# Latent attention of a two-layer diffusion backbone: denominators one position earlier, maxima spread out, and the row of maxima written by ScalarE

## The chip, the cores and the metric

The kernel runs on one core of one Trainium2 chip. The metric is the device time of one execution in microseconds. The engines are named as in the profile: PE is TensorE, DVE is VectorE, ACT is ScalarE, POOL is GpSimd, and SP issues most of the transfers. PEld is the loading of weights into PE.

## The reference

Two layers of attention and mixture of experts over 1024 latent tokens and 256 context tokens of width 1024. The second layer's attention is multi-head latent attention, and the change is in it alone:

```
c_q, c_kv, k_rope = split(h @ w_in)
q  = rms_norm(c_q)  @ w_uq            # 16 heads x (64 plain + 32 rotary)
kv = rms_norm(c_kv) @ w_ukv           # 16 heads x (64 plain keys + 64 values)
s  = einsum(q, k) * scale             # 1024 queries against 1280 keys
p  = softmax(s);  o = einsum(p, v)
```

## The kernel before

`stage_latent_attention` works in 16 steps. A step s is one pair of heads (p = s // 2) and one half of the queries (512 of them). Inside a step the keys go by in ten chunks of 128. PE's program is written out by hand as 20 positions in each step; position i works on chunk i // 2 of head i % 2 of the pair.

What PE does at a position stands in this order in the code:

- `chunk`: three matmuls that give the scores of 128 keys against 512 queries, in the bank `ps_b` of that head. ACT turns them into `probs` with an exponential (`exps`). An extra row of the operands subtracts the query's maximum, so a step's first chunk of each head needs that head's row (`row_ready`).
- `mix`: probabilities times values into `ps_o`, for both heads, at the positions of `MIX_AT` (and the last two chunks of the step before at positions 0 and 1).
- `denominators` of the step before, at `DENOM_AT`: ones times the sums `acc` of the probabilities into `ps_d`. DVE adds up the sums of head 0 (`add`), POOL those of head 1.
- `project_q` at positions 1 to 4: the queries of the next step, head 0 at positions 1 and 2, head 1 at positions 3 and 4. The semaphore `q_full` rises when a head's projection is complete, so at positions 2 and 4.
- `unit` at the positions of `UNIT_AT`: raw scores of 128 queries of the next step against all 1280 keys into `ps_a`. There is one `ps_a` and eight units in a step: unit (j, u) is queries 128u onward of head j. DVE reduces each unit to its maxima (`maximum`, 128x1280 to 128x1) before the next unit may write `ps_a`.
- `rows` at positions 13 and 19: the four columns of maxima of one head are transposed into the row `ps_m`, which is then negated into the extra row of `q_hi` (`row`). Before, DVE does this.

At position 6 the first unit of the next step waits for `q_turning` of both heads, because the rotation `turn` (three DVE instructions: `q_cos`, `q_sin`, `q_raw`) reads the projected queries out of the same `ps_a`.

DVE works through its own list in order. At the head of a step it is: last `add` of the step before; `turn` of head 0; `add(s, 1)`; `finish(s - 1)` (a reciprocal of `ps_d`, then `ps_o` times it into `outs`); `turn` of head 1; `add(s, 2)`. After that the maxima alternate with the adds, and in odd steps there are two instructions `rest_k` (the low part of the next pair's keys). After even steps PE projects the next pair's keys (`project_k`), and ACT copies and rounds them in the odd step that follows.

SP loads the projection weights of the next pair and stores `outs`. None of the instructions that the change moves issues a transfer.

Of the kernel before, what the change touches and what calls it, by code (L numbers as in the profile page):

```python
# [23 lines left out]
ACT = mybir.ActivationFunctionType  # L24
# [20 lines left out]
B_QD = B_NOPE + B_ROPE  # L45
# [988 lines left out]
def stage_latent_attention(nc, io, dr, const, cqT, ckvT, kT):  # L1034
# [3 lines left out]
    STEPS, CH, RING, POS = 16, NT_ALL, 6, 2 * NT_ALL  # L1038
    PAIRS = B_HEADS // 2
    KQ, KV = B_QR // P, B_KVR // P  # L1040
    UN, ADDS = 8, CH - 1
    UNIT_AT = {6: (0, 0), 8: (0, 1), 9: (0, 2), 11: (0, 3), 13: (1, 0), 14: (1, 1), 16: (1, 2), 18: (1, 3)}
    ROWS_AT = {13: 0, 19: 1}
    MIX_AT = {6: 0, **{2 * c + 5: c for c in range(1, 8)}}
    TAIL_AT = {0: 8, 1: 9}
    DENOM_AT = 3

    with Stage(nc, "mla") as st:
        wq, wk = st.sb("wq", [P, KQ, 2, P]), st.sb("wk", [P, KV, 2, B_NOPE])
# [30 lines left out]
        with nc.Block() as block:  # L1080
# [192 lines left out]
            @block.scalar  # L1273
            def _(act):
                for n in range(2):
                    for t in range(NT_ALL):
                        u = n * NT_ALL + t
                        act.wait_ge(v_full, u + 1)
                        nc.scalar.activation(v_all[:, t, n * HV:(n + 1) * HV, :], a_bank(u % 3).rearrange("p (h e) -> p h e", e=B_V),
                                             ACT.Copy).then_inc(v_read, 1)  # L1280

                def copy_k(p, n):
                    at, size = N_CUTS[n]
                    act.wait_ge(k_full, 3 * p + n + 1)
                    if p:
                        act.wait_ge(k_split, 2 * p)
                    for j in range(2):
                        nc.scalar.activation(kT[j][0:B_NOPE, at:at + size], a_bank(n)[j * B_NOPE:(j + 1) * B_NOPE, 0:size],
                                             ACT.Copy).then_inc(k_copied, 1)

                def round_k(p, j):
                    act.wait_ge(k_copied, 6 * p + 5 + j)
                    if p >= 2:
                        act.wait_ge(key_scored, 2 * POS * (p - 1))
                    nc.scalar.activation(k_hi[p % 2][j][0:B_QD, :], kT[j][0:B_QD, :], ACT.Copy).then_inc(k_rounded, 1)

                def copy_q(s, j):
                    act.wait_ge(q_full, 2 * s + j + 1)
                    if s:
                        act.wait_ge(q_split, 2 * s + j - 1)  # L1300
                    nc.scalar.activation(q_raw[j][0:B_NOPE, :], a_bank(j)[0:B_NOPE, :], ACT.Copy).then_inc(q_copied, 1)

                def round_q(s, j):
                    act.wait_ge(q_copied, 2 * s + j + 1)
                    act.wait_ge(q_turning, 3 * (2 * s + j + 1))
                    if s >= 2:
                        act.wait_ge(key_scored, POS * (s - 1))
                    nc.scalar.activation(q_hi[s % 2][j][0:B_QD, :], q_raw[j][0:B_QD, :], ACT.Copy).then_inc(q_rounded, 1)

                def exps(s, c, j):  # L1310
                    n = CH * s + c
                    act.wait_ge(key_scored, exp_at(s, c, j))
                    if n >= RING and j == 0:
                        act.wait_ge(mixed, n - RING + 1)
                        act.wait_ge(first_added, added_at(*divmod(n - RING, CH)))
                    if n >= RING and j == 1:
                        act.wait_ge(second_added, added_at(*divmod(n - RING, CH)))
                    if n < 4 and j == 0:
                        act.wait_ge(v_full, 2 * NT_ALL)
                    nc.scalar.activation(probs[:, n % RING, j, :], ps_b[j][:, :], ACT.Exp, scale=B_SCALE).then_inc(exp_done, 1)  # L1320

                for n in range(3):
                    copy_k(0, n)
                for j in range(2):
                    round_k(0, j)
                for j in range(2):
                    copy_q(0, j)
                for j in range(2):
                    round_q(0, j)
                for s in range(STEPS):  # L1330
                    nxt = s + 1 < STEPS
                    keys = s % 2 == 1 and nxt
                    for i in range(POS):
                        if keys and i < 3:
                            copy_k((s + 1) // 2, i)
                        exps(s, i // 2, i % 2)
                        if nxt and i in (2, 4):
                            copy_q(s + 1, i // 2 - 1)
                        if nxt and i in (4, 6):
                            round_q(s + 1, i // 2 - 2)  # L1340
                        if keys and i in (3, 5):
                            round_k((s + 1) // 2, i // 2 - 1)

            @block.vector
            def _(dve):
# [26 lines left out]
                        dve.wait_ge(row_full, 2 * s + j - 1)  # L1372
                    nc.vector.tensor_reduce(top[:, 4 * j + u:4 * j + u + 1], ps_a[:, 0:TALL], AX, ALU.max).then_inc(max_ready, 1)  # L1373

                def row(s, j):
                    dve.wait_ge(row_full, 2 * s + j + 1)
                    if s >= 2:
                        dve.wait_ge(key_scored, POS * (s - 1))
                    nc.vector.tensor_scalar(q_hi[s % 2][j][B_QD:B_QD + 1, :], ps_m[0:1, :], -1.0, None, ALU.mult).then_inc(row_ready, 1)

                def add(s, c):
                    here, sum_at = (CH * s + c) % RING, acc[s % 2][0]
                    dve.wait_ge(exp_done, exp_at(s, c, 0))
                    if c == 1:
                        if s >= 2:
                            dve.wait_ge(denom_full, s - 1)
                        nc.vector.tensor_tensor(sum_at[:, :], probs[:, here - 1 if here else RING - 1, 0, :], probs[:, here, 0, :], ALU.add).then_inc(first_added, 1)
                    else:
                        dve.wait_ge(first_added, ADDS * s + c - 1)
                        nc.vector.tensor_tensor(sum_at[:, :], sum_at[:, :], probs[:, here, 0, :], ALU.add).then_inc(first_added, 1)  # L1390

                def finish(s):
                    dve.wait_ge(denom_full, s + 1)
                    if s:
                        dve.wait_ge(out_done, s)
                    nc.vector.reciprocal(inv[:, :], ps_d[:, :]).then_inc(inv_ready, 1)
                    dve.wait_ge(inv_ready, s + 1)
                    dve.wait_ge(mixed, CH * (s + 1))
                    if s >= 2:
                        dve.wait_ge(stored[s % 2], 16 * (s // 2))  # L1400
                    nc.vector.tensor_tensor(outs[s % 2][:, :], ps_o[:, :], inv[:, :], ALU.mult).then_inc(out_done, 1)  # L1401
# [7 lines left out]
                for j in range(2):  # L1409
                    for u in range(4):  # L1410
                        maximum(0, j, u)
                    row(0, j)
                for s in range(STEPS):
                    z, nxt = s + 1, s + 1 < STEPS
                    keys = s % 2 == 1 and nxt
                    if s:
                        add(s - 1, 9)
                    if nxt:
                        turn(z, 0)
                    add(s, 1)  # L1420
                    if s:
                        finish(s - 1)
                    if nxt:
                        turn(z, 1)
                    add(s, 2)
                    if nxt:
                        rest_q(z, 0)
                        maximum(z, 0, 0)
                        rest_q(z, 1)
                    add(s, 3)  # L1430
                    if keys:
                        rest_k(z // 2, 0)
                    if nxt:
                        maximum(z, 0, 1)
                    add(s, 4)
                    if keys:
                        rest_k(z // 2, 1)
                    if nxt:
                        maximum(z, 0, 2)
                        maximum(z, 0, 3)  # L1440
                    add(s, 5)
                    if nxt:
                        maximum(z, 1, 0)
                        row(z, 0)
                    add(s, 6)
                    if nxt:
                        maximum(z, 1, 1)
                        maximum(z, 1, 2)
                    add(s, 7)
                    if nxt:  # L1450
                        maximum(z, 1, 3)
                        row(z, 1)
                    add(s, 8)
                add(STEPS - 1, 9)
                finish(STEPS - 1)


# [890 lines left out]
```

## Time and profile before

| | |
|---|---|
| median of 3 runs | 4174.45 us (4169.91 to 4187.52) |
| the profiled execution, its own time | 4168.1 us |
| its span, first to last instruction | 4166.2 us |
| PE busy over the span | 3273.1 us (79%) |
| DVE busy | 2278.1 us (55%) |
| ACT busy | 1526.0 us (37%) |
| POOL busy | 819.3 us (20%) |
| mean granted clock of PE | 0.896 of full |

The profile is of one execution. Durations in it are in us unless marked ns. A busy PE is not PE at its peak: the ends of matmuls are modelled, so this text counts from start to start. The granted clock has two levels, 1.00 (2.4 GHz) and 0.50 (1.2 GHz); a number between them is a mean over a stretch.

### The profile page before, as it was taken

What the parts mean: (1) busy time and instruction counts of PE and PEld (TensorE: products, weight loads), DVE (VectorE), ACT (ScalarE), POOL (GpSimd) and SP (SyncE); (2) the same over time, 40 slices, a digit from 0 to 9 for tenths busy, and PEclk for the clock granted to TensorE, in tenths of its full rate; (3) what the DMA queues carried; (4) which work ended last, traced back from release to release, by engine and by line L of the source; (5) the groups of instructions that cost most, each with busy time, mean ns of one, the idle gap of its engine ahead of it and who ended that gap; (6) DMA issues with size and microseconds to landing.
All of it is one profiled execution on the core that took longest, in us unless ns stands there. A gap on an engine that the chain in (4) does not pass through costs nothing. (4 is left out here: it accounts for less than half of the span.)

```text
span 4166.2 us, 41786 instructions
## 1 busy us (share of the span) xinstructions
PE 3273.1 (79%) x13654; PEld 2134.9 (51%) x13654; DVE 2278.1 (55%) x2162; ACT 1526.0 (37%) x1526; POOL 819.3 (20%) x515
## 2 busy tenths in 40 slices
PE   4599799978549999995087899989979189999980
PEld 0256566644337777774053444444434177777760
DVE  0211344423437777774722666666633377777766
ACT  0100222211136666663222333333311166666652
POOL 0010000002122222220400222222222222222214
PEclk7699899989779999998598899999989599999995
DMA  9611232252169999995510000000032199999965
GB/s 385 234 57 47 65 105 89 90 185 101 42 230 355 359 360 360 361 357 212 204 53 17 8 11 11 12 16 11 6 113 106 73 346 357 361 363 359 360 261 181
DMA packets 154899, 751.87 MB, mean 180 GB/s; under 512 B 37680, under 2 KB 64368, under 8 KB 121168
## 3 DMA queue, kind: packets, MB, share of 16 engines
q1 hardware_dynamic: 127568, 651.50, 41.9%
q0 software_dynamic: 16688, 56.23, 3.7%
q10 hardware_dynamic: 10528, 42.67, 2.5%
q8 instruction: 64, 1.05, 0.1%
q14 instruction: 51, 0.42, 0.0%
HBM read 640.34 MB, written 115.25 MB: 181 GB/s over the span
## 5 line engine op out<-in xcount | busy, mean ns | idle before, releaser
L2092 DVE TENSOR_TENSOR moe_wd_lo<-moe_wd,moe_wd_hi 128x4096 fp32r<-128x4096 f32 x71 | 314.2, 4426 | 301.9 <-ACT moe_wd_hi L2024 301.9
L2024 ACT ACTIVATE moe_wd_hi<-moe_wd 128x4096 fp32r<-128x4096 f32 x71 | 257.5, 3627 | 342.7 <-DVE moe_y L2110 338.9
L1320 ACT ACTIVATE mla_probs<-mla_ps_b 128x512 f32<-128x512 f32 x320 | 189.8, 596 | 455.0 <-PE mla_ps_b L1224 449.6
L2092 DVE TENSOR_TENSOR moe_wg_lo<-moe_wg,moe_wg_hi 128x4096 fp32r<-128x4096 f32 x71 | 313.7, 4418 | 27.6 <-ACT moe_wg_hi L2024 27.5
L1949 PE MATMUL moe_ps_y<-moe_wd_hi,moe_aT_hi 128*128 128x512 f32 x568 | 233.3, 411 | 120.2 <-DVE moe_aT_lo L2092 120.2
L2092 DVE TENSOR_TENSOR moe_wu_lo<-moe_wu,moe_wu_hi 128x4096 fp32r<-128x4096 f32 x71 | 313.5, 4416 | 2.3 <-ACT moe_wu_hi L2024 2.3
L1937 POOL DMA_INDIRECT moe_rows<-scratch_h,moe_index x71 | 295.0, 4154 | 57.6 <-POOL moe_index L1934 57.6
L2024 ACT ACTIVATE moe_wu_hi<-moe_wu 128x4096 fp32r<-128x4096 f32 x71 | 258.1, 3636 | 74.6 <-DMA moe_wu<-in_moe_w_up 74.6
L1949 PE MATMUL moe_ps_g<-moe_wg_hi,moe_xT_hi 128*128 128x512 f32 x568 | 235.2, 414 | 42.5 <-DVE moe_xT_lo L2092 24.2
L2024 ACT ACTIVATE moe_wg_hi<-moe_wg 128x4096 fp32r<-128x4096 f32 x71 | 257.5, 3627 | 8.2 <-DMA moe_wg<-in_moe_w_gate 7.9
L1373 DVE TENSOR_REDUCE mla_top<-mla_ps_a 128x1 f32<-128x1280 f32 x128 | 190.6, 1489 | 115.6 <-PE mla_ps_a L1200 115.6
L1934 POOL COPY moe_index<-ff_tokens 128x1 int32 (+1 forms) x71 | 51.6, 727 | 974.9 <-PE moe_ps_x L1959 964.3
L1142 POOL TENSOR_TENSOR mla_acc<-mla_acc,mla_probs 128x512 f32<-128x512 f32 x128 | 163.4, 1276 | 406.1 <-ACT mla_probs L1320 406.1
L1949 PE MATMUL moe_ps_u<-moe_wu_hi,moe_xT_hi 128*128 128x512 f32 x568 | 230.5, 406 | 0.0
L1951 PE MATMUL moe_ps_g<-moe_wg_hi,moe_xT_lo 128*128 128x512 f32 x568 | 227.4, 400 | 0.0
L1950 PE MATMUL moe_ps_g<-moe_wg_lo,moe_xT_hi 128*128 128x512 f32 x568 | 227.4, 400 | 0.0
L1950 PE MATMUL moe_ps_y<-moe_wd_lo,moe_aT_hi 128*128 128x512 f32 x568 | 225.5, 397 | 0.0
L1951 PE MATMUL moe_ps_y<-moe_wd_hi,moe_aT_lo 128*128 128x512 f32 x568 | 225.4, 397 | 0.0
L1950 PE MATMUL moe_ps_u<-moe_wu_lo,moe_xT_hi 128*128 128x512 f32 x568 | 224.6, 395 | 0.0
L1951 PE MATMUL moe_ps_u<-moe_wu_hi,moe_xT_lo 128*128 128x512 f32 x568 | 224.5, 395 | 0.0
L742 ACT ACTIVATE wat_probs<-wat_ps_b 128x512 f32<-128x512 f32 x168 | 100.4, 598 | 280.6 <-PE wat_ps_b L669 167.9
L1231 PE MATMUL mla_ps_o<-mla_probs,mla_v_all 128*64 128x512 f32 x640 | 195.6, 694 | 1.7 <-DVE mla_outs L1401 1.7
(257 smaller groups left out, 6466.5 us busy)
## 6 DMA issues: line engine op xcount, KB each, us to landing
moe_wg<-in_moe_w_gate SPq DMA_DIRECT2D x71, 2048.0 KB, 11.3
moe_wu<-in_moe_w_up SPq DMA_DIRECT2D x71, 2048.0 KB, 11.5
moe_wd<-in_moe_w_down SPq DMA_DIRECT2D x71, 2048.0 KB, 8.9
mods_w<-in_ada_w SPq DMA_DIRECT2D x24, 2048.0 KB, 27.7
scratch_y<-moe_y ACTq DMA_DIRECT2D x71, 512.0 KB, 10.4
scratch_y<-wat_zeros SPq DMA_DIRECT2D x14, 1024.0 KB, 4.3
scratch_y<-wat_zeros SPq DMA_DIRECT2D x26, 512.0 KB, 2.7
out_x<-scratch_x SPq DMA_DIRECT2D x18, 512.0 KB, 4.7
```

Of the source, the lines that this page charges most:

```text
L742: nc.scalar.activation(probs[s % 2][:, c, :], ps_b[n % 2][:, :], ACT.Exp, scale=A_SCALE).then_inc(exp_done, 1)
L1142: nc.gpsimd.tensor_tensor(sum_at[:, :], sum_at[:, :], probs[:, here, 1, :], ALU.add).then_inc(second_added, 1)
L1231: last = nc.tensor.matmul(ps_o[j * B_V:(j + 1) * B_V, :], v_all[:, c, 2 * (s // 2) + j, :], probs[:, (CH * s + c) % RING, j, :], start=(c ...
L1320: nc.scalar.activation(probs[:, n % RING, j, :], ps_b[j][:, :], ACT.Exp, scale=B_SCALE).then_inc(exp_done, 1)
L1373: nc.vector.tensor_reduce(top[:, 4 * j + u:4 * j + u + 1], ps_a[:, 0:TALL], AX, ALU.max).then_inc(max_ready, 1)
L1934: nc.gpsimd.tensor_copy(index[b][:, :], tokens[:, bass.ds(n, 1)]).then_inc(index_ready, 1)
L1937: pool.indirect_dma_start(rows[b][:, :], None, dr["h"], bass.IndirectOffsetOnAxis(index[b][:, :], 0)).then_inc(gathered[b], 16)
L1949: nc.tensor.matmul(out, hi[:, k, :], w_hi[:, k, at], start=(k == 0), stop=False)
L1950: nc.tensor.matmul(out, hi[:, k, :], w_lo[:, k, at], start=False, stop=False)
L1951: last = nc.tensor.matmul(out, lo[:, k, :], w_hi[:, k, at], start=False, stop=(k == chunks - 1))
L2024: nc.scalar.activation(flat(hi), flat(tile), ACT.Copy).then_inc(ready, 1)
L2092: nc.vector.tensor_tensor(flat(lo), whole, flat(hi), ALU.subtract).then_inc(split, 1)
```

## The change

Four edits, all in `stage_latent_attention`:

1. `DENOM_AT` goes from 3 to 2, so PE's `denominators(s - 1)` stands ahead of the second half of `project_q(s + 1, 0)` instead of ahead of the first half of `project_q(s + 1, 1)`.
2. On DVE, `finish(s - 1)` and `add(s, 1)` change places.
3. Three units move up by one position each (13 to 12, 16 to 15, 18 to 17), and DVE's maxima and `rest_k` are interleaved with the adds in another way.
4. `row` moves from DVE (a TENSOR_SCALAR times -1) to ACT (an ACTIVATE Copy with scale -1), after the exponentials of positions 14 and 19.

```
-    UNIT_AT = {6: (0, 0), 8: (0, 1), 9: (0, 2), 11: (0, 3), 13: (1, 0), 14: (1, 1), 16: (1, 2), 18: (1, 3)}
+    UNIT_AT = {6: (0, 0), 8: (0, 1), 9: (0, 2), 11: (0, 3), 12: (1, 0), 14: (1, 1), 15: (1, 2), 17: (1, 3)}
-    DENOM_AT = 3
+    DENOM_AT = 2
...
+                def row(s, j):
+                    act.wait_ge(row_full, 2 * s + j + 1)
+                    if s >= 2:
+                        act.wait_ge(key_scored, POS * (s - 1))
+                    nc.scalar.activation(q_hi[s % 2][j][B_QD:B_QD + 1, :], ps_m[0:1, :], ACT.Copy, scale=-1.0).then_inc(row_ready, 1)
...
+                        if nxt and i in (14, 19):
+                            row(s + 1, i // 19)
...
-                def row(s, j):
-                    dve.wait_ge(row_full, 2 * s + j + 1)
-                    if s >= 2:
-                        dve.wait_ge(key_scored, POS * (s - 1))
-                    nc.vector.tensor_scalar(q_hi[s % 2][j][B_QD:B_QD + 1, :], ps_m[0:1, :], -1.0, None, ALU.mult).then_inc(row_ready, 1)
...
-                    add(s, 1)
                     if s:
                         finish(s - 1)
+                    add(s, 1)
                     if nxt:
                         turn(z, 1)
...
                     add(s, 3)
-                    if keys:
-                        rest_k(z // 2, 0)
                     if nxt:
                         maximum(z, 0, 1)
                     add(s, 4)
-                    if keys:
-                        rest_k(z // 2, 1)
                     if nxt:
                         maximum(z, 0, 2)
-                        maximum(z, 0, 3)
+                    if keys:
+                        rest_k(z // 2, 0)
                     add(s, 5)
                     if nxt:
+                        maximum(z, 0, 3)
                         maximum(z, 1, 0)
-                        row(z, 0)
                     add(s, 6)
                     if nxt:
                         maximum(z, 1, 1)
-                        maximum(z, 1, 2)
+                    if keys:
+                        rest_k(z // 2, 1)
                     add(s, 7)
                     if nxt:
+                        maximum(z, 1, 2)
+                    add(s, 8)
+                    if nxt:
                         maximum(z, 1, 3)
-                        row(z, 1)
-                    add(s, 8)
```

## Rows read from the trace of the kernel before

**Rows 1.** The stage as one stretch: length, busy time per engine (instructions), clock, DMA.
```profile
2276.50:3072.80 796.30, 712.37 (x2497) 353.28 (x2497) 520.97 (x473) 259.39 (x437) 188.63 (x172) 0.92 0.03 10
```

**Rows 2.** Waits of the stage: who waited for whom, us in total, times, longest.
```profile
PE mla_ps_a L1200 <- DVE mla_q_raw L1355: 41.9, 15, 2.9
...
PE mla_ps_a L1200 <- DVE mla_top L1373: 21.2, 22, 1.4
```

**Rows 3.** Timeline, PE, position 3 of one step: start, us, what.
```profile
2700.14 0.39 PE L1224 MATMUL mla_ps_b<-mla_q_hi,mla_k_lo 96*128 96x512 f32 x1
...
2700.46 1.08 PE L1239 MATMUL mla_ps_d<-mla_acc,all_ones 128*64 128x512 f32 x4
...
2701.47 1.98 PE L1184 MATMUL mla_ps_a<-layer_cqT,mla_wq 128*128 128x512 f32 x4
```

**Rows 4.** Timeline of the same step, DVE's chain and POOL beside it.
```profile
2699.87 0.69 DVE L1353 TENSOR_TENSOR mla_q_cos<-mla_ps_a,layer_rope_b 32x512 f32<-32x512 f32 x1 [5.75 <-PE mla_ps_a L1184]
...
2701.24 1.27 POOL L1139 TENSOR_TENSOR mla_acc<-mla_probs 128x512 f32<-128x512 f32 x1 [8.92 <-ACT mla_probs L1320]
2701.32 1.73 DVE L1355 TENSOR_TENSOR mla_q_raw<-mla_q_cos,mla_q_sin 32x512 f32<-32x512 f32 x1
...
2703.08 0.69 DVE L1387 TENSOR_TENSOR mla_acc<-mla_probs 128x512 f32<-128x512 f32 x1
...
2703.80 3.36 DVE L1396 RECIPROCAL mla_inv<-mla_ps_d 128x512 f32<-128x512 f32 x1
...
2707.59 1.27 POOL L1142 TENSOR_TENSOR mla_acc<-mla_acc,mla_probs 128x512 f32<-128x512 f32 x1 [5.08 <-ACT mla_probs L1320]
...
2707.92 0.69 DVE L1353 TENSOR_TENSOR mla_q_cos<-mla_ps_a,layer_rope_b 32x512 f32<-32x512 f32 x1
```

**Rows 5.** Timeline, PE: the last matmul of position 6's chunk and the first unit.
```profile
2706.88 0.39 PE L1224 MATMUL mla_ps_b<-mla_q_hi,mla_k_lo 96*128 96x512 f32 x1
...
2710.20 1.41 PE L1200 MATMUL mla_ps_a<-mla_k_hi,mla_q_hi 96*128 96x512 f32 x3 [2.93 <-DVE mla_q_raw L1355]
```

**Rows 6.** Two stretches around that pause, one in the last step; columns as rows 1.
```profile
2706.00:2709.60 3.60, 1.27 (x6) 0.71 (x4) 3.47 (x5) 1.99 (x4) 1.27 (x1) 1.00 0.62 176
2709.70:2716.40 6.70, 6.20 (x14) 2.26 (x14) 4.33 (x6) 1.23 (x2) 0.60 (x1) 0.50 0.01 3
...
3047.10:3050.30 3.20, 3.20 (x8) 1.00 (x9) 0.09 (x1) 0.60 (x1) 1.27 (x1) 0.58 0.08 29
```

**Rows 7.** Timeline of the first step: a DVE add that starts while POOL adds.
```profile
2324.28 1.27 POOL L1142 TENSOR_TENSOR mla_acc<-mla_acc,mla_probs 128x512 f32<-128x512 f32 x1 [1.90 <-ACT mla_probs L1320]
2324.86 1.24 DVE L1390 TENSOR_TENSOR mla_acc<-mla_acc,mla_probs 128x512 f32<-128x512 f32 x1
```

**Rows 8.** Timeline, PE: units of positions 8, 9 and 14, mix of 15.
```profile
2717.55 0.74 PE L1200 MATMUL mla_ps_a<-mla_k_hi,mla_q_hi 96*128 96x512 f32 x3
...
2719.87 0.84 PE L1200 MATMUL mla_ps_a<-mla_k_hi,mla_q_hi 96*128 96x512 f32 x3 [0.88 <-DVE mla_top L1373]
...
2729.17 0.74 PE L1200 MATMUL mla_ps_a<-mla_k_hi,mla_q_hi 96*128 96x512 f32 x3
...
2730.53 1.08 PE L1231 MATMUL mla_ps_o<-mla_probs,mla_v_all 128*64 128x512 f32 x4
```

**Rows 9.** Timeline of an odd step: the second `rest_k`, the unit of position 11.
```profile
2673.53 1.48 DVE L1367 TENSOR_TENSOR mla_k_lo<-layer_kT,mla_k_hi 96x1280 fp32r<-96x1280 f32 x1
...
2676.46 0.85 PE L1200 MATMUL mla_ps_a<-mla_k_hi,mla_q_hi 96*128 96x512 f32 x3 [1.07 <-DVE mla_top L1373]
```

**Rows 10.** Groups of the stage by line: busy, mean ns, idle before.
```profile
L1373 DVE TENSOR_REDUCE mla_top<-mla_ps_a 128x1 f32<-128x1280 f32 x121 | 180.2, 1489 | 107.6 <-PE mla_ps_a L1200 107.6
...
L1379 DVE TENSOR_SCALAR mla_q_hi<-mla_ps_m 1x512 fp32r<-1x512 f32 x31 | 21.2, 683 | 12.7 <-PE mla_ps_m L1209 12.1
...
L1301 ACT ACTIVATE mla_q_raw<-mla_ps_a 64x512 f32<-64x512 f32 x30 | 17.8, 592 | 33.6 <-PE mla_ps_a L1184 33.6
```

**Rows 11.** Timeline of the last step: a pause of PE.
```profile
3045.94 1.08 PE L1231 MATMUL mla_ps_o<-mla_probs,mla_v_all 128*64 128x512 f32 x4 [1.72 <-DVE mla_outs L1401]
```

More of the change, by code:

```diff
@@ L1329, in _ @@
                     round_q(0, j)
+                for j in range(2):
+                    row(0, j)
                 for s in range(STEPS):
@@ L1411, in _ @@
                         maximum(0, j, u)
-                    row(0, j)
                 for s in range(STEPS):
@@ L1447, in _ @@
                         maximum(z, 1, 1)
-                        maximum(z, 1, 2)
+                    if keys:
+                        rest_k(z // 2, 1)
                     add(s, 7)
                     if nxt:
+                        maximum(z, 1, 2)
+                    add(s, 8)
+                    if nxt:
                         maximum(z, 1, 3)
-                        row(z, 1)
-                    add(s, 8)
-                add(STEPS - 1, 9)
+                add(STEPS - 1, CH - 1)
                 finish(STEPS - 1)
```

## The prediction

> **What bounds the kernel now.** Only the latent attention is touched, so I read the busy table and the 40 slices first for where it lies, and then asked for the stage as one stretch [rows 1]. It takes 796 us, and PE is busy for 712 of them at a mean clock of 0.92. DVE is busy 521 us, ACT 259, POOL 189. So PE sets the pace, and a change can only act through what PE does, what it waits for, and its clock.
>
> The table of waits comes next [rows 2]. PE waits 41.9 us in 15 places (once in each step but the last, 2.8 us each) for `q_raw`, the end of DVE's `turn` of head 1, and 21.2 us in 22 places for a maximum. 22 is 15 + 7: one per step, and one more in the seven odd steps that carry `rest_k`.
>
> Then the timeline of one step. The reader is to see [rows 5] that PE ends position 6's chunk near 2707.3 and starts the first unit at 2710.20, after a pause of 2.93. The stretches around it show the price beside the pause itself [rows 6]: the clock is 1.00 before, and for the 6.7 us that begin in the pause it is 0.50, the 1.2 GHz level, with PE busy 6.2 of them. Work in that stretch takes twice its time, so about 3.1 us more are lost. The pause at position 6 costs some 6 us a step.
>
> What ends it is DVE's list [rows 4]. It starts when `q_full` of head 0 arrives (2699.87, after 5.75 idle), and from there to 2710.1 DVE has no idle: `turn` of head 0, `add(s, 1)` at 2703.08, `finish` from 2703.80, `turn` of head 1 from 2707.92, whose three instructions take 2.2. Whatever delays this chain, from the arrival of `q_full` on, lengthens the pause one for one.
>
> **Edit 1, the denominators at position 2.** The work is the same, but now it stands in front of the matmuls that raise `q_full` of head 0. Its cost [rows 3]: from the last matmul of a chunk (2700.14) to the next operation behind the denominators (2701.47) are 1.33, of which 1.01 are start to start of the denominators (2700.46 to 2701.47). Part of the rest is the chunk's own last matmul, so the delay is between 1.0 and 1.33; I take 1.1. From position 3 on PE's own sequence is where it was. DVE however starts its chain 1.1 later. Its 5.75 of idle before are no cover: it waits there for just this signal. Nor should PE wait for the sums: the last add needs 0.69 of DVE behind the last maximum, and PE has the rows, two chunks, two mixes and a projection to do before position 2. The chain up to the reciprocal moves as a block: `q_raw` of head 0 starts 0.08 behind POOL's add and takes 1.73, where `q_cos` takes 0.69 [rows 4], and POOL's add is also behind position 3's chunk, which moves by the same 1.1. So that collision stays.
>
> **Edit 2, finish ahead of add(s, 1).** Both stand between the two turns before and after, so the order saves nothing for `turn` of head 1. What it changes is what runs beside the add. Before, the add ran at 2703.08, with POOL idle, in 0.69. After, it comes behind the finish: 2703.08 + 1.1 for the reciprocal's start, and 4.12 for the finish (2703.80 to 2707.92) give 2708.3. POOL adds from 2707.59 to 2708.86 [rows 4]. What such an encounter costs is seen in the first step [rows 7]: DVE's add started 0.58 after POOL's and took 1.24, ending 0.55 after it. So here the end is 2709.4 instead of 2709.0, 0.4 late. Bounds: 0 if they miss each other, and 1.05 if they start together as `q_raw` does. I take 0.4.
>
> The Trainium skill (SBUF — State Buffer, Who interferes with whom) says that a DVE instruction with two SBUF inputs contends with a GpSimd instruction that reads SBUF, and that the one issued second is held until the first is done. By that rule the add would start its work at POOL's end, 2708.86, and with 0.69 more end at 2709.55, 0.55 late instead of 0.4. The rule speaks against this edit: the add now sits where POOL is busy. The trace agrees with the rule in kind (1.24 and 1.73 in the meetings of [rows 7, 4]).
>
> Edits 1 and 2 together: the pause grows by 1.5 a step (1.0 to 2.4), in 15 steps: +22 us (15 to 36).
>
> **The clock under a longer pause.** The low stretch begins inside the pause and ends at 2716.4 [rows 6]. If it keeps its end, a pause 1.5 longer takes 1.5 us of work out of it and gives back half, 0.75 a step: -11 us. If it moves with the pause, nothing: 0. I take -6, the middle.
>
> **Edit 3, the units.** Two units in a row on the one `ps_a` can't start closer than 2.32, as at positions 8 and 9 (2717.55 to 2719.87, a wait of 0.88) [rows 8]: a unit, its maximum of 1.49 [rows 10], two handovers. Before, the later units stood at 13, 14, 16, 18, with a mix of about 1.0 or a second chunk between; their waits were nil. After, 14 and 15 are neighbours. Between the unit of position 14 (2729.17) and the end of position 15's chunk (mix at 2730.53) lie 1.36, so the unit of 15 waits about 1.0. In 15 steps: +15 (0.88 as at 9, up to 1.1: 13 to 17). Between 11 and 12 a mix and a chunk stand, 0.7 + 1.0 + 0.8 = 2.5 from start to start, just over 2.32: nothing in an ordinary step, where DVE gets to the maximum at once.
>
> In the seven odd steps `rest_k` decides. Before, the second one (1.48 at 2673.53) stood ahead of the third maximum, and PE waited 1.07 for that [rows 9]; this goes, with its handover about -1.2. After, the first stands with an add between maxima of units 11 and the one before: 1.48 + 0.69 (up to 1.8 when POOL meets it) + 1.49, 3.7 to 4.8 us, against 2.5 of PE between the units; so position 12 waits 1.2 to 2.3, say 1.7. The second stands in the same way before the maximum of position 15's unit, against 0.7 + 1.0 + 0.8 + 0.7 = 3.2 of PE: position 17 waits 0.5 to 1.6, say 1.0. Together -1.2 + 1.7 + 1.0 = +1.5 a step, 7 steps: +10 (4 to 19).
>
> **Edit 4, the row on ACT.** It takes 31 instructions of 0.683 off DVE, 21 us, but at places where DVE has idle beside it: it waits 107.6 us in all for units [rows 10]. On ACT the nearest row is a copy of 64x512 out of PSUM, 0.592 [rows 10]. Queued behind it are an exponential (positions 15 and 0) and in odd steps `copy_k`; ACT is idle two thirds of the stage [rows 1]. The second row is needed by position 1's chunk, a position later. I cost it at nothing (-1 to +3; without the cover it would be 0.6 for each of 15 steps, 9 us).
>
> The last step gains about 1: its denominators end earlier and its finish held the mix for 1.72 [rows 11].
>
> **Sum.** 22 - 6 + 15 + 10 - 1 = +40. On the profiled execution's own 4168.1 that is 4208. The median of the three runs shown is 6 above the profiled one; I add 2 of that: 4210.
>
> **Rivals.**
> A, no measurable change. The pause grows by the least (15), the slow stretch keeps its end (-11), neighbours at 14 and 15 cost 13 or, should the longer pause have loosened what follows, less, and odd steps break even: +0 to +20, 4168 to 4190. For it: the first unit's followers are paced by DVE, with room. Against: the 0.88 at positions 8 and 9 comes in all steps.
> B, faster. If DVE's chain came in earlier, so that the pause no longer brings the clock down, each step would gain the 3.1 lost at 0.50: 15 x 3.1 = 46, and 4122. It decides where the pause is well under 1.72, the shortest in these rows with a lower clock behind it [rows 6, 11]. Only a reciprocal that began right at the denominators' end could do that; it stands behind `turn` of head 0, which the edit makes later. If only `q_raw` and POOL changed their order (they start 0.08 apart), 1.05 a step would come back, -16, which ends in A's range.
> C, much slower. New pauses bring the clock down a second time. The pause of 1.72 in the last step [rows 11] is followed by a stretch at a mean of 0.58 [rows 6]; the wait of about 1.7 at position 12 of seven odd steps is as long. A low stretch that costs 1.6 to 3.1 there gives 11 to 22 more, and the 15 longer pauses could hold theirs open as long again (up to 1.7 each, 25): 4221 to 4255. The Trainium skill (TensorE: Matmul & The Clock Gate, HAM oscillation) has the clock fall again whenever the engine idles for long between bursts, which speaks for C.
>
> **Chances.** My sum, 4190 to 4225: 0.60. A: 0.14. B: 0.05. C: 0.21. A measurement of this kernel tells about 0.5%, 21 us, from no change. Slower by more than that needs 4195: most of the sum's range and C, 0.79. Within: 0.15. Faster: 0.06. The range: the low end 4178 leaves B and half of A out, the high end 4243 the upper part of C; within it lie 8 in 10. The bounds of the terms make 15 - 11 + 13 + 4 - 1 = +20 and 36 + 17 + 19 + 3 = +75, 4188 and 4243.
>
> **What would show it.** In the profile after: `q_cos` of head 0 starts 1.1 later against position 1, right after the denominators; `add(s, 1)` takes about 1.1 instead of 0.69; PE's wait for `q_raw` grows from 2.8 to 4.3 a place, 64 us in all; its waits for maxima go from 22 to about 37 places or more; the row costs about 0.6 on ACT and nobody waits for it. I am wrong if the pause at position 6 does not grow, or if the clock after it stays at 1.00.

## The result, and the profile after

The changed kernel takes 4225.9 us (median of 3 runs, 4220.03 to 4232.73) against 4174.45: ratio 1.0115, 95% interval 1.0081 to 1.0149, so 34 to 62 us slower. The profiled execution went from 4168.1 to 4220.03, +51.9. The forecast was 4210 with a range of 4178 to 4243.

The waits of the latent attention after, from its first step on, columns as in [rows 2]:

```profile
PE mla_ps_a L1200 <- DVE mla_q_raw L1365: 62.8, 15, 4.4
...
PE mla_ps_a L1200 <- DVE mla_top L1383: 46.5, 44, 1.8
```

The wait for `q_raw` grew by 20.9 in the same 15 places, the wait for maxima by 25.3, from 22 places to 44. The two make 46.2 of the 51.9; where the rest lies is told below. Two steps of the changed kernel show both waits. First the chain to position 6, DVE, POOL and PE (timeline, as [rows 3 to 5]):

```profile
2728.93 1.08 PE L1239 MATMUL mla_ps_d<-mla_acc,all_ones 128*64 128x512 f32 x4
...
2731.96 0.69 DVE L1363 TENSOR_TENSOR mla_q_cos<-mla_ps_a,layer_rope_b 32x512 f32<-32x512 f32 x1 [10.06 <-PE mla_ps_a L1184]
...
2738.48 1.27 POOL L1142 TENSOR_TENSOR mla_acc<-mla_acc,mla_probs 128x512 f32<-128x512 f32 x1 [3.86 <-ACT mla_probs L1326]
...
2739.19 1.10 DVE L1391 TENSOR_TENSOR mla_acc<-mla_probs 128x512 f32<-128x512 f32 x1
...
2742.60 0.77 PE L1200 MATMUL mla_ps_a<-mla_k_hi,mla_q_hi 96*128 96x512 f32 x1 [4.42 <-DVE mla_q_raw L1365]
```

The denominators end at 2730.01, 1.95 before DVE starts its chain with `q_cos`; DVE still waits for the queries that stand behind them. The add at 2739.19 runs beside POOL's and takes 1.10 where it took 0.69 [rows 4]. The pause is 4.42 instead of 2.93 [rows 5].

Then the units of positions 12, 14, 15 and 17 of an odd step:

```profile
2707.36 0.82 PE L1200 MATMUL mla_ps_a<-mla_k_hi,mla_q_hi 96*128 96x512 f32 x3 [1.75 <-DVE mla_top L1383]
2708.02 0.39 PE L1222 MATMUL mla_ps_b<-mla_q_hi,mla_k_hi 97*128 97x512 f32 x1
...
2710.73 0.40 PE L1224 MATMUL mla_ps_b<-mla_q_hi,mla_k_lo 96*128 96x512 f32 x1
2710.96 0.74 PE L1200 MATMUL mla_ps_a<-mla_k_hi,mla_q_hi 96*128 96x512 f32 x3
2711.54 0.39 PE L1222 MATMUL mla_ps_b<-mla_q_hi,mla_k_hi 97*128 97x512 f32 x1
...
2712.00 0.39 PE L1224 MATMUL mla_ps_b<-mla_q_hi,mla_k_lo 96*128 96x512 f32 x1
...
2713.15 2.57 DVE L1377 TENSOR_TENSOR mla_k_lo<-layer_kT,mla_k_hi 96x1280 fp32r<-96x1280 f32 x1
2713.29 0.86 PE L1200 MATMUL mla_ps_a<-mla_k_hi,mla_q_hi 96*128 96x512 f32 x3 [0.90 <-DVE mla_top L1383]
...
2717.78 0.84 PE L1200 MATMUL mla_ps_a<-mla_k_hi,mla_q_hi 96*128 96x512 f32 x3 [1.03 <-DVE mla_top L1383]
```

The unit waits 1.75 at 12. At 15 it waits 0.90, in even steps too, and starts 2.33 behind the unit of 14. It waits 1.03 at 17, where `rest_k` met POOL's add and took 2.57 instead of 1.48 [rows 9].

These rows also show that a wait costs more than its entry. The unit of 14 waits for nothing: it starts 0.23 behind the chunk's last matmul, and the next chunk 0.58 behind it. The wait of 15 is counted from the modelled end of the matmul at 2712.00, which is 0.39 behind its start, so 0.16 of the delay is not in it. Behind the unit of 12, which waited, the next chunk starts 0.66 later instead of 0.58. Together that is 0.24 us for each new wait. The table of waits does not have it, as PE counts as busy in that time.

The stretch behind the pause in this step and in the next, columns as in [rows 6], and one of the first step:

```profile
2740.90:2747.60 6.70, 5.00 (x12) 2.14 (x14) 5.46 (x8) 0.70 (x2) 0.00 (x0) 0.50 0.00 0
2795.49:2802.32 6.83, 6.72 (x14) 2.26 (x14) 3.98 (x5) 1.23 (x2) 1.11 (x1) 0.50 0.00 0
2327.87:2334.70 6.83, 6.83 (x16) 3.91 (x17) 2.80 (x3) 1.19 (x2) 1.27 (x1) 0.50 0.00 0
```

The clock is again 0.50. PE is busy for 5.0 us of it in one step and for 6.7 in the next, where it was 6.2 in the step of [rows 6]. The fall in the first step is new: the kernel before kept 1.00 there, behind the same wait of 1.42.

One more view serves all runs below: the stretch from the first reciprocal of the stage to the last, 15 spans with the same work in every kernel but the padded ones (e7, e9, e12) and those that finish earlier in the step (e6, e11: 19 matmuls more). Its length less PE's busy time is what PE waited. The busy time changes with the clock and, by the above, with the number of waits. Before, then after:

```profile
2359.82:3068.74 708.92, 646.36 (x2279) 317.93 (x2277) 468.61 (x427) 238.09 (x400) 174.84 (x158) 0.93 0.03 10
```
```profile
2365.61:3119.95 754.34, 647.18 (x2277) 315.62 (x2275) 481.83 (x400) 254.39 (x428) 178.76 (x158) 0.94 0.03 10
```

+45.4 = +44.6 of waiting and +0.8 of busy time. The +0.8 hides two things. Summed over the parts of it at half clock, PE is busy for 91.6 us before and for 81.4 after. Half of the difference, 5.1, is what the clock gave back. So the rest of the busy time grew by 5.9. That is 0.28 for each of the 21 new waits for maxima, near the 0.24 read above.

Another 5.8 come ahead of the first reciprocal: 1.0 before position 6 of the first step, 0.9 from its new wait at 15, and 3.9 of busy time, of which the fall of the clock in the first step is 3.4. The last 0.8 come behind the last reciprocal.

### The profile page after: what moved, and what is told of

It is laid out like the page before. It is cut to its first block and busy times, and to the rows that moved or that the text cites. A ratio compares the mean times of both kernels' runs of the same rounds, so it can differ in the third digit from the quotient of the medians.

```text
span 4218.2 us, 41786 instructions
## 1 busy us (share of the span) xinstructions
PE 3279.6 (78%) x13654; PEld 2136.5 (51%) x13654; DVE 2288.2 (54%) x2130; ACT 1545.1 (37%) x1558; POOL 826.9 (20%) x515
## 5 line engine op out<-in xcount | busy, mean ns | idle before, releaser
L1200 PE MATMUL mla_ps_a<-mla_k_hi,mla_q_hi 96*128 96x512 f32 (+1 forms) x384 | 114.4, 411 | 124.1 <-DVE mla_q_raw L1365 65.1
```

The source lines that it names most:

```text
L1200: last = nc.tensor.matmul(ps_a[:, at:at + size], q_hi[s % 2][j][0:B_QD, u * P:(u + 1) * P], k_hi[p % 2][j][0:B_QD, at:at + size], start=Tr ...
```

## The experiments

| run | median us | ratio to before (95%) | stretch | PE busy | of it at half clock | PE not busy |
|---|---|---|---|---|---|---|
| before | 4174.45 | | 708.9 | 646.4 | 91.6 | 62.6 |
| changed | 4225.9 | 1.0115 (1.0081 to 1.0149) | 754.3 | 647.2 | 81.4 | 107.2 |
| e1 denominators alone | 4174.44 | 0.9998 (0.9989 to 1.0007) | 708.2 | 629.3 | 56.9 | 78.9 |
| e2 finish first alone | 4169.79 | 0.9986 (0.9974 to 0.9999) | 700.9 | 640.1 | 77.0 | 60.9 |
| e3 edits 1 and 2 | 4180.92 | 1.0013 (1.0004 to 1.0023) | 717.0 | 634.2 | 66.2 | 82.8 |
| e4 edits 3 and 4 | 4199.9 | 1.0057 (1.0042 to 1.0072) | 733.2 | 646.1 | 78.1 | 87.1 |
| e5 row alone | 4176.5 | 0.9999 (0.9987 to 1.001) | 709.1 | 646.6 | 92.1 | 62.5 |
| e6 early finish | 4151.55 | 0.9944 (0.9927 to 0.996) | 686.2 | 643.6 | 83.9 | 42.7 |
| e7 before, pause filled | 4148.42 | 0.9938 (0.9922 to 0.9955) | 675.1 | 650.8 | 20.5 | 24.3 |
| e8 changed, units 16, 18 | 4194.25 | 1.0047 (1.003 to 1.0063) | 731.5 | 641.9 | 77.1 | 89.6 |
| e9 e1, pause filled | 4156.46 | 0.9963 (0.9951 to 0.9976) | 693.5 | 668.5 | 26.9 | 25.0 |
| e10 changed, rest_k back | 4218.84 | 1.0104 (1.0086 to 1.0122) | 743.4 | 646.6 | 79.4 | 96.8 |
| e11 new order | 4078.18 | 0.9773 (0.9757 to 0.9789) | 620.7 | 605.5 | 0 | 15.2 |
| e12 changed, pause filled | 4191.99 | 1.0045 (1.003 to 1.006) | 725.9 | 678.6 | 17.1 | 47.3 |

The runs of the kernel before on the same chips had medians of 4172.07 to 4175.49. The last four columns are of the profiled execution.

**e1.** `DENOM_AT = 2` in the kernel before.

> Edit 1 alone on the kernel before: the denominators at position 2, everything else as before. My theory (DVE's chain from the arrival of the queries of head 0 to the first unit sets the pause, and this edit starts it 1.1 us later): the pause of position 6 grows from 2.93 to about 4.0, the add of head 0 stays at 0.69, waits for maxima stay at 22 places, and the time rises by 8 to 17 us, 4182 to 4191. Rival (only the new neighbours among the units cost, PE has slack around the denominators): pause 2.93, time within 3 us of the kernel before.

The pause grew as expected (58.8 us in 15 places, longest 4.1), and the time did not move. The stretch says where it went:

```profile
2366.20:3074.38 708.18, 629.29 (x2275) 313.39 (x2274) 468.86 (x427) 237.52 (x399) 174.88 (x158) 0.95 0.03 10
```

16.3 us more of waiting, 17.1 less of busy time, mean clock 0.95 instead of 0.93. Two neighbouring steps show how:

```profile
2620.68:2624.09 3.41, 3.41 (x9) 1.13 (x7) 3.36 (x5) 0.07 (x1) 0.00 (x0) 0.50 0.01 2
2668.46:2675.29 6.83, 4.33 (x10) 1.97 (x10) 6.43 (x10) 0.85 (x2) 0.00 (x0) 0.50 0.10 38
```

In one the clock is low for 3.4 us only, in the next PE is busy for 4.3 of the 6.8; before it was 5.5 to 6.6 in each step but the last. A longer pause left less work in the slow stretches: 56.9 us in all instead of 91.6. My mechanism of the pause held, its price did not.

**e2.** `finish(s - 1)` ahead of `add(s, 1)`, nothing else.

> Edit 2 alone: finish ahead of add(s, 1), the denominators at position 3. My theory: the add now starts near 2707.2 on the clock of the trace before, 0.4 ahead of POOL's add, so POOL is the one that waits and the add takes 0.69; the pause stays at 2.9 and the time within 3 us of the kernel before. Rival (the order itself costs, as the add stands right ahead of the second turn): the pause grows by 0.4 or more and the time by 6 or more.

No cost, as expected: the longest pause is 2.8. The 4 to 6 us gained lie in the busy time (-6.3), with 14.6 us less of it at half clock.

**e3.** Both edits.

> Edits 1 and 2 together, units and row as before. My theory: pause 4.42 as in the changed kernel, of which 0.4 is the add that takes 1.1 under POOL's; time +11 to +22, 4185 to 4196, and 4 to 6 above the run with edit 1 alone. Rival (the two edits are only two names of one delay): the same time as with edit 1 alone.

Pause 4.4, +20.2 of waiting, -12.2 of busy time, given back by the clock. The wait is the forecast one, the time lies 4 us under the range; it is 6.5 above e1, just over the 4 to 6 expected.

**e4.** The changed kernel with `DENOM_AT = 3` and `add(s, 1)` ahead of `finish(s - 1)`.

> The changed kernel with edits 1 and 2 taken back: units at 12, 15 and 17, maxima in the new order, row on ACT. My theory: the pause is 2.93 again, the neighbours at 14 and 15 cost 0.9 to 1.0 in each of 15 steps and the odd steps 1.5 to 2.6 more; +25 to +33, 4199 to 4207, so that the parts add up to the whole. Rival (the maxima have room and the pause carries nearly all of the 50 us): within 8 us of the kernel before.

+25, of it 24.5 of waiting. The busy time did not change, because two things cancelled: the clock gave 6.8 back, and the 21 new waits took 6.5 beyond their entries. These edits are the larger part of the loss.

**e5.** Edit 4 on the kernel before.

> Edit 4 alone on the kernel before: the row of maxima written by ACT, everything else as before. My theory (ACT is idle two thirds of the stage and the row is needed one position later): no wait of PE for it, time within 4 us of the kernel before. Rival (the row queues behind exponentials and holds position 1 of the next step): a new wait of 0.3 to 0.6 in each of 15 steps, +5 to +9.

Nothing. The row takes 0.585 on ACT, and nobody waits for it. So e4's loss is edit 3's.

**e6.** In the kernel before:

```
-    DENOM_AT = 3
+    DENOM_AT = 1
...
+                    if s:
+                        finish(s - 1)
                     if nxt:
                         turn(z, 0)
                     add(s, 1)
-                    if s:
-                        finish(s - 1)
```

> The kernel before with the denominators at position 1 (behind the last mix of the step before) and finish as the first thing of DVE, ahead of the turn of head 0, in the 5.7 us that DVE idles there. My theory (the reciprocal inside the chain is what makes the pause): the turn of head 1 starts as soon as its queries are there, the pause falls from 2.93 to about 0.9, and the clock after it stays at 1.00: 2.0 + 3.1 in 14 or 15 steps, -70 to -78, 4098 to 4106. If the clock falls all the same, only the 2.0: -28, 4147. Rival (denominators ahead of the queries cost what they cost in the change): the queries of head 0 are 1.1 late and the time rises or stays.

The pause fell to 0.9 (13.9 us in 15 places), and the time by 24, 4 short of the 28 for the case in which the clock falls all the same; it did, 13 times. New waits took over at position 9: 1.41 in even steps, and 2.82 in odd ones, since the first `rest_k` now comes when the second unit is already there:

```profile
2661.11 1.48 DVE L1367 TENSOR_TENSOR mla_k_lo<-layer_kT,mla_k_hi 96x1280 fp32r<-96x1280 f32 x1
...
2664.05 1.22 PE L1200 MATMUL mla_ps_a<-mla_k_hi,mla_q_hi 96*128 96x512 f32 x2 [2.82 <-DVE mla_top L1373]
```

**e7.** In the kernel before, ahead of the waits of the first unit, for the queries of the third step onward, so in 14 steps; the products are not used:

```
+                        for _ in range(12):
+                            nc.tensor.matmul(ps_m[:, :], k_hi[(s - 1) // 2 % 2][0][0:B_QD, 0:P], q_hi[(s - 1) % 2][0][0:B_QD, :], start=True, stop=True)
```

> The kernel before, with 12 needless matmuls of 512 columns into the idle bank of the row (ps_m) in front of the first unit, from the third step on; nothing reads them. They take about 2.6 us, less than the pause of 2.93, so they are work added to the kernel. My theory (the pause costs twice, once itself and once by the half clock after it): the clock stays at 1.00 after it in 14 steps and the time falls by 40 to 46 us, to about 4130. Rival (the clock falls for another reason than the pause, or fewer matmuls per us are no loss): time within 5 us of the kernel before.

168 needless matmuls made the kernel 26 us faster. The mean clock of the stretch is 0.98, its length -33.8 in the profiled execution, which is 7 us under the median. So the half clock behind the pause is a price of its own. The gain is smaller than forecast; five single falls remain in the profiled stretch and cost 10.2.

**e8.** In the changed kernel `16: (1, 2), 18: (1, 3)`.

> The changed kernel with its last two units at positions 16 and 18 again instead of 15 and 17; all else as changed. My theory (neighbours at 14 and 15 can't be closer than 2.32): PE's waits for maxima lose the 0.9 of position 15 in all steps and what odd steps lost at 17; 15 to 22 us faster than the changed kernel, 4204 to 4211, if the clock gives nothing back or takes nothing more. Rival (DVE's new order of maxima and adds is what costs): within 5 us of the changed kernel, 4221 to 4231.

32 us faster than the changed kernel, more than forecast: 17.5 of waiting and 5.3 of busy time in the stretch. Both units went back, so this is the price of the two places together. Of the 17.5, the neighbours at 14 and 15 are 12.6 (0.90 in 14 steps); the rest is the wait at 17, 0.31 at 18. The kernel stayed 20 us slower than before, through the pause and the wait at 12.

**e9.** e1 with 17 matmuls in its pause.

> Edit 1 alone (denominators at position 2) with its pause of about 4.1 filled by 17 needless matmuls from the third step on, as the run with the filled pause did with 12 for 2.93. Edit 1 alone changed nothing in time although its pause was 1.2 longer in each of 14 steps. My theory (the clock gave that back, since less of the slow stretch was spent on work): with the clock held at 1.00 there is nothing to give back, and the 1.1 to 1.2 of each step show: 14 to 17 us slower than the run with 12 matmuls, 4162 to 4166. Rival (the longer pause was absorbed elsewhere, by slack before the next position): the same time as with 12 matmuls, within 5 us of 4148.

8 us above e7 in the medians, between the two theories and under the forecast. The profiled stretches lie 18.4 apart, but they are of e9's longest execution and of e7's shortest. The intervals of the two ratios overlap slightly, so it is likely and not shown that edit 1 costs once the clock can't return it.

**e10.** The changed kernel with both `rest_k` ahead of the maxima, as before.

> The changed kernel with DVE's two rest_k back at their places of before (ahead of the second and third maximum); units as changed. My theory (rest_k sets the extra waits of the seven odd steps): the waits of 1.7 at position 12 and 1.0 at 17 go, 1.07 at 11 comes back, PE's wait for maxima falls from 51 to about 39 us, and the time by 8 to 14 us against the changed kernel, if the clock gives nothing back. Rival (the neighbours at 14 and 15 carry all of it): within 4 us of the changed kernel.

In the stretch the waits for maxima fell by 10.3, from 44.2 to 33.9, and the length by 11. The median fell by 7, just under the forecast. The intervals of the two ratios overlap, so the size is not settled by the times.

**e12.** The changed kernel with 19 matmuls in its pause.

> The changed kernel with its pause of 4.42 filled by 19 needless matmuls (about 4.1 us) from the third step on. The edits alone measured +5 (1 and 2) and +24 (3 and 4), together +51; in the traces PE's waits add up, while the clock gave back 12 to 17 us where edits 1 (and 2) stood alone and nothing in the changed kernel. My theory (what does not add up is the clock): with the clock held, only the waits are left, 21 us of the pause (now filled) and 24 to 30 of the maxima above the filled kernel before at 4148, so 4190 to 4200, 25 to 35 faster than the changed kernel. If the waits of 1.7 at position 12 bring the clock down by themselves in the seven odd steps, 10 to 20 more, 4205 to 4215. Rival (the parts interact through some other queue, not the clock): filling gives nothing, 4220 or more.

34 us faster than the changed kernel. With the clock nearly held (mean 0.99), the change costs 44 over e7. In five of the seven odd steps the clock fell within 2 us of the end of the 1.75 wait at position 12, for 3.4 us; in the other two it did not. In this one the wait ends at 2488.98:

```profile
2489.55:2492.96 3.41, 3.41 (x9) 1.11 (x7) 2.09 (x2) 0.60 (x1) 1.07 (x1) 0.50 0.00 0
```

The five cost 8.5 us.

**e11.** The order that came out of it. PE: `DENOM_AT = 1` and

```
UNIT_AT = {6: (0, 0), 7: (0, 1), 9: (0, 2), 10: (0, 3), 12: (1, 0), 14: (1, 1), 16: (1, 2), 18: (1, 3)}
```

DVE: `add(s - 1, 9)`, `finish`, `turn` 0, `add` 1, `turn` 1, maximum, `add` 2, maximum, `rest_q` 0, `add` 3, maximum, `rest_q` 1, `add` 4, maximum, `rest_k` 0, `add` 5, maximum, `add` 6, maximum, `rest_k` 1, `add` 7, maximum, `add` 8, maximum. The row is on ACT.

> An order built from the findings: denominators at position 1, finish ahead of the turns, units at 6, 7, 9, 10, 12, 14, 16, 18 (no unit of an even position has its neighbour right behind it), the first maximum ahead of add(s, 2), rest_q behind the second and third maximum, rest_k behind the maxima of units 4 and 6, the row on ACT. My theory: the wait for q_raw is 0.9, no wait for a maximum is over 1, the clock stays at 1.00 in most steps; against the kernel before 28 from the pause, 13 to 20 from the maxima and up to 45 from the clock: 4085 to 4100. If the clock falls all the same in each step, 4130 to 4140. Rival (a crowded DVE makes new waits in place of the old, as the early finish alone did at position 9): 4150 or more.

4078.18, 2.3% faster than the kernel before, beyond the forecast range.

```profile
2355.34:2976.07 620.73, 605.50 (x2298) 310.12 (x2298) 479.68 (x404) 256.50 (x432) 183.90 (x159) 1.00 0.04 12
```

The waits in it:

```profile
PE mla_ps_a L1200 <- DVE mla_q_raw L1365: 12.9, 14, 0.9
PE mla_ps_a L1200 <- DVE mla_top L1383: 2.2, 7, 0.3
```

No fall of the clock in the whole stretch: 47 us less of waiting and 41 less of busy time, with the 19 matmuls more in it. The 91.6 us at half clock are gone, which is worth 45.8.

## Why the prediction came out as it did

**Edit 1, 1.1 later.** It held: e1 alone took the longest pause from 2.9 to 4.1. One of my signs was placed wrongly: `q_cos` does not start right after the denominators, but 1.95 behind them, when the projection that they delay is done.

**Edit 2, 0.4 for the meeting with POOL.** It held: 1.10 instead of 0.69, and in e2, where the add comes ahead of POOL's, nothing. The rule of the Trainium skill (SBUF — State Buffer, Who interferes with whom) agrees with this in kind; by it the add would have ended 0.15 later than it did.

**The two together, +22.** The pause grew by 1.49 in 14 steps, and the table of waits has +20.9. I had counted 15 steps; in the first one nothing is finished, and its pause stays at 0.9.

**The clock, -6.** It came out as -1.7, of two parts. In the stretch the clock gave back 5.1, near my -6. The middle of two cases was luck: in every other step PE was busy for 5.1 of the 6.8 us, near the first of my two cases, and in the ones between for 6.7, which is the second. In the first step it took 3.4 that I had no term for. I also weighed the give-back as a thing of the pause alone. It was 17.4 in e1 and 12.7 in e3, which has the same pause as the changed kernel. So edits that add up in their waits do not add up in time: +5 (e3) and +25 (e4) make 30, the change made 51. In the stretch they make 32 against 45, and the clock is what is missing: it gave back 12.7 and 6.8 apart, and 5.1 together. Where the clock is nearly held, it adds up: from e7 to e12 the stretch grew by 51, for 20.9 of pause (now filled), 24.6 of waits for maxima and 5.9 beyond their entries. Why the stretches fall as they do in each kernel was not tried.

**Edit 3, +15 and +10.** The waits for maxima rose by 25.3, my 25. They are 0.9 at position 15 in 15 steps and 1.75 + 1.03 - 1.07 = 1.7 in seven odd ones, where I had 1.0 and 1.5. e8 shows the price of 15 and 17, e10 that of `rest_k`. What I had wrong is the price of a wait. I costed each as about its entry in the table, and each takes some 0.3 more: 5.9 in the stretch, and about 0.5 in the first step. e4 and e10, with 21 new waits too, have 6.5 and 6.4 of it, e8 with 7 has 2.8, and e1, e3 and e5 with none have 0.3, 0.5 and 0.

**Edit 4, nothing.** It held (e5).

**The sum.** I had 22 - 6 + 25 - 1 = 40. The profiled executions give 20.9 - 1.7 + 25.3 + 6.4 - 0.7, and 1.8 outside: 1.0 before position 6 of the first step, 0.8 behind the last reciprocal. That is 52.0, against 51.9 measured. The short side is the price of the waits beyond their entries (6.4) and the fall of the clock in the first step (3.4).

**The rivals.** C named the clock falling a second time for the 1.75 at position 12. In the changed kernel every step but the last has one low stretch and none has a second. With the pause filled (e12) the clock does fall behind that wait, in five of seven steps, for 8.5 us: what C named exists, but did not come on top here. B asked for a pause well under 1.72. e6 had it at 0.9 and the clock still fell, with other waits of 1.4 to 2.8 left; e11, with none over 0.9 in the stretch, kept the clock.

## What to carry to other kernels

Before work is moved ahead on a busy engine, ask what it is moved in front of: denominators one place earlier were of use to nobody, and the queries behind them started the chain that PE waits for. A reciprocal belongs where its engine idles for the next signal, not between two parts of the chain. A pause of PE can have two prices, its length and the slow stretch behind it, and of these runs only e11, whose longest wait in the stretch is 0.9 us, got the second one back whole. And when the waits of two traces are compared, count the waits as well as their time: each new one costs something that its entry does not show.

## What the runs showed of the hardware

- Needless matmuls in a pause paid: 12 per step, -26 us (e7), and 19 per step on the changed kernel, -34 us (e12).
- A pause 1.2 us longer in 14 steps cost nothing in time (e1), the clock returning 17.1 us of busy time for 16.3 of waiting.
- DVE's `rest_k` (96x1280, two SBUF inputs) took 2.57 instead of 1.48 when it started 0.05 behind POOL's add.
- A wait of PE cost 0.24 to 0.3 us beyond its entry: 0.16 ahead of the unit and 0.08 behind it, start to start, and 5.9 us for 21 new waits.
- Like waits did not always have the same clock behind them: in the first step, behind 0.9 and 1.42, it kept 1.00 in the kernel before and fell for 6.8 us in the changed one.
